# Forget and value units in halves at the start, sums of squares on GpSimd, and tile 0's flips and update at later places

### What does this kernel compute?

```python
def _rmsnorm(x, g):
    r = lax.rsqrt(jnp.mean(x * x, axis=-1, keepdims=True) + EPS)
    return x * r * g

h = _rmsnorm(x, mix_norm)                 # x: 2048 x 1024
u, v, q, f, i, og, gates = _split_cols(h @ w_in, IN_SIZES)
# f (forget) and i (values): 512 columns each, 4 heads of 128
forget = lb + (1.0 - lb) * sigmoid(f)
k = (1.0 - lb) * sigmoid(-f)
# state = decay * state + (decayed k)^T i, over all earlier positions
b = _hgrn2_branch(q, f, i, og, lb, hg_norm_g)
a = _gmlp_branch(gelu(u), gelu(v), ln_g, ln_b, ws, bs)
y = sigmoid(gate_a) * (a @ w_br_gm) + sigmoid(gate_b) * (b @ w_br_hg)
x = x + y @ w_out
x = _rmsnorm(x + conv_ffn(_rmsnorm(x, ffn_norm), ...), final_norm)
```

### What does the change do?

The first halves (four of eight row blocks) of the four forget units and both halves of the first two value units are loaded, split and multiplied ahead of the forget units' second halves. Both token blocks of tile 0's values go to two banks together. ScalarE squares tile 0 in two halves, and GpSimd adds the squares of tiles 0 and 2 (tile 1 and tiles 3 and on stay on VectorE). The warm-up loop goes from 30 to 23 products. On TensorE the first factor broadcast, the sums of tile 1, the bias products, tile 0's key flips and its state update stand at other places in the order; ScalarE loads a table at the start and copies tile 0's first values later. VectorE's queue from the scaling of tile 0 to the first tile of the loop is as before.

```diff
 RAW_TILES = 2
 
 
-WARM = 30
+WARM = 23
 
 
 CHUNKS = (slice(0, KD // 2), slice(KD // 2, KD))
+WHOLE = slice(0, KD)
+
+
+PIECES = [(RES_F + h, CHUNKS[0]) for h in range(NH)]
+PIECES += [(RES_I + n, ks) for n in range(2) for ks in CHUNKS]
+PIECES += [(RES_F + h, CHUNKS[1]) for h in range(NH)]
+PIECES += [(RES_I + n, WHOLE) for n in range(2, NH)]
+N_PIECES = len(PIECES)
+
+
+SIDE_SUMS = (0, 2)
 
 
...
+        def load_piece(i):
+
+            u, ks = PIECES[i]
+            dst, here, _ = place_of(u)
+            if piece_of(u) != i:
+                here = piece_in[i]
+            sp.dma_start(dst[:, ks, :], w_units[u][:, ks, :]).then_inc(here, 16)
+
         sp.dma_start(params[:, :], par).then_inc(par_in, 16)
+        load_piece(0)
         load_first(0)
-        sp.dma_start(raw[0][:, CHUNKS[0], :], w_units[0][:, CHUNKS[0], :]).then_inc(unit0_first, 16)
-        sp.dma_start(raw[0][:, CHUNKS[1], :], w_units[0][:, CHUNKS[1], :]).then_inc(raw_in[0], 16)
+        for i in range(1, 8):
+            load_piece(i)
         load_first(1)
-        for u in range(1, 5):
-            load_unit(u)
+        for i in range(8, 12):
+            load_piece(i)
         consts = ((ident[:, :], ident_in), (gm_w[:, :, :], gm_wt), (lnb_row[:, :], ln_b.broadcast_to([P, NH * P])),
                   (bs_row[:, :], gm_bs.broadcast_to([P, NH * P])), (masks[:, :], masks_in))
         sp.dma_start(*consts[0]).then_inc(ident_here, 16)
-        for u in range(5, RESIDENT):
-            load_unit(u)
+        for i in range(12, N_PIECES):
+            load_piece(i)
         load_x(1)
         for dst, src in consts[1:]:
             sp.dma_start(dst, src).then_inc(consts_in, 16)
...
         po.wait_ge(zeroed, 3)
 
+        adds = [0]
+
+        def add(dst, a, b):
+
+            op = po.tensor_tensor(h_f32[:, dst, :], h_f32[:, a, :], h_f32[:, b, :], ALU.add)
+            adds[0] += 1
+            op.then_inc(half_summed, 1)
+            po.wait_ge(half_summed, adds[0])
+            return op
+
+        for i in range(2):
+            po.wait_ge(half_squared, i + 1)
+            k = 4 * i
+            add(slice(k, k + 2), slice(k, k + 2), slice(k + 2, k + 4))
+            add(k, k, k + 1)
+        po.tensor_tensor(h_f32[:, 0, :], h_f32[:, 0, :], h_f32[:, 4, :], ALU.add).then_inc(sum_made, 1)
+
+        po.wait_ge(sum_made, 1)
         po.wait_ge(consts_in, N_CONST)
         po.memset(gm_w[GM_CHUNK:P, :, 0:GM_CHUNK], 0.0).then_inc(gm_w_cut, 1)
         po.wait_ge(gm_w_cut, 1)
+
+        po.wait_ge(sq_made, 2)
+        add(slice(0, 4), slice(0, 4), slice(4, 8))
+        add(slice(0, 2), slice(0, 2), slice(2, 4))
+        po.tensor_tensor(h_f32[:, 0, :], h_f32[:, 0, :], h_f32[:, 1, :], ALU.add).then_inc(sum_made, 1)
 
     @block.scalar
     def _(act):
...
+        def piece_hi(i):
+
+            u, ks = PIECES[i]
+            src, here, value = place_of(u)
+            act.wait_ge(*((here, value) if piece_of(u) == i else (piece_in[i], 16)))
+            act.activation(res_hi[u][:, ks, :], src[:, ks, :], ACT.Copy).then_inc(hi_made, 1)
+
+        def square_half(i):
+
+            act.activation(h_f32[:, CHUNKS[i], :], x_early[:, CHUNKS[i], :], ACT.Square).then_inc(half_squared, 1)
 
         def behind(m):
 
...
 
         act.wait_ge(par_in, 16)
+        act.activation(scratch[:, 0:1], eps[:, 0:1], ACT.Sqrt)
+        piece_hi(0)
         for k in range(4):
             first_hi(0, k)
-        act.wait_ge(unit0_first, 16)
-        act.activation(res_hi[0][:, CHUNKS[0], :], raw[0][:, CHUNKS[0], :], ACT.Copy).then_inc(first_hi_made, 1)
-        act.wait_ge(raw_in[0], 16)
-        act.activation(res_hi[0][:, CHUNKS[1], :], raw[0][:, CHUNKS[1], :], ACT.Copy).then_inc(hi_made, 1)
+        for i in range(1, 6):
+            piece_hi(i)
+        square_half(0)
+        piece_hi(6)
+        piece_hi(7)
         for k in range(4, KD):
             first_hi(0, k)
-        split_hi(1)
-        split_hi(2)
-        square(0)
-        for u in range(3, 7):
-            split_hi(u)
+        piece_hi(8)
+        piece_hi(9)
+        square_half(1)
+        for i in range(10, N_PIECES):
+            piece_hi(i)
         root(0)
-        split_hi(7)
         first_inverse(0)
         square(1)
         for k in range(KD):
             first_hi(1, k)
         root(1)
-        values(0, 0)
         sigmoids(0, 0)
         sigmoids(0, 1)
         first_inverse(1)
         sigmoids(0, 2)
         sigmoids(0, 3)
+        values(0, 0)
         values(0, 1)
         square(2)
         keys_copy(0, 0)
...
         dve.wait_ge(zeroed, 3)
-        def first_unit(ks, made, lo):
-            dve.wait_ge(made, 1)
-            dve.tensor_tensor(res_lo[0][:, ks, :], raw[0][:, ks, :], res_hi[0][:, ks, :].bitcast(F32), ALU.subtract).then_inc(lo, 1)
-
+        def piece_lo(i):
+
+            u, ks = PIECES[i]
+            dve.wait_ge(hi_made, i + 1)
+            dve.tensor_tensor(res_lo[u][:, ks, :], place_of(u)[0][:, ks, :], res_hi[u][:, ks, :].bitcast(F32),
+                              ALU.subtract).then_inc(lo_made, 1)
+
+        piece_lo(0)
         for k in range(4):
             first_lo(0, k)
-        first_unit(CHUNKS[0], first_hi_made, first_lo_made)
-        first_unit(CHUNKS[1], hi_made, lo_made)
+        for i in range(1, 8):
+            piece_lo(i)
         for k in range(4, KD):
             first_lo(0, k)
-        split_lo(1)
-        split_lo(2)
-        sum_squares(0)
-        split_lo(3)
-        split_lo(4)
+        for i in range(8, N_PIECES):
+            piece_lo(i)
         dve.wait_ge(ident_here, 16)
         first_factors(0)
-        for u in range(5, RESIDENT):
-            split_lo(u)
         for h in range(NH):
             first_scale(0, h)
         sum_squares(1)
...
         for n in range(1, TILES):
             nxt = n + 1 < TILES
-            if nxt:
+            if nxt and n + 1 not in SIDE_SUMS:
                 sum_squares(n + 1)
             if nxt and n > 1:
                 lower_sum(n + 1)
...
         def forget_column(n, h, between=None):
             c = col_f(n, h)
-            b = c % 2 if n else FIRST_BANKS[h]
-            if n:
-                bank_free(c)
-            if n or h:
-                pe.wait_ge(hi_made, RES_F + h + 1)
-            if n == 0 and h == 0:
-
-                hi, lo = res_hi[RES_F], res_lo[RES_F]
-                for k in range(KD):
-                    if k == 0:
-                        pe.wait_ge(first_hi_made, 1)
-                    if k == KD // 2:
-                        pe.wait_ge(hi_made, 1)
+            bank_free(c)
+            three(bank[c % 2][:, 0:T], res_hi[RES_F + h], res_lo[RES_F + h], lambda k: h_hi[:, k, half(n)],
+                  lambda k: h_lo[:, k, half(n)], range(KD),
+                  ready=input_ready(n) if h == 0 else None, between=between).then_inc(col_done, 1)
+
+        def first_column(h, part):
+
+            hi, lo, dst = res_hi[RES_F + h], res_lo[RES_F + h], bank[FIRST_BANKS[h]][:, 0:T]
+            piece = piece_of(RES_F + h, part)
+            ks = range(part * KD // 2, (part + 1) * KD // 2)
+            pe.wait_ge(hi_made, piece + 1)
+            if h == 0:
+                for k in ks:
                     pe.wait_ge(hx_hi_made, k + 1)
-                    pe.matmul(bank[0][:, 0:T], hi[:, k, :], h_hi[:, k, half(0)], start=k == 0, stop=False)
+                    pe.matmul(dst, hi[:, k, :], h_hi[:, k, half(0)], start=k == 0, stop=False)
+                    if k == ks[0]:
+                        pe.wait_ge(lo_made, piece + 1)
+                    pe.matmul(dst, lo[:, k, :], h_hi[:, k, half(0)], start=False, stop=False)
                     pe.wait_ge(hx_lo_made, k + 1)
-                    pe.matmul(bank[0][:, 0:T], hi[:, k, :], h_lo[:, k, half(0)], start=False, stop=False)
-                    if k == 1:
-                        pe.wait_ge(first_lo_made, 1)
-                    if k == KD // 2:
-                        pe.wait_ge(lo_made, RES_F + 1)
-                    for j in range(k + 1) if k == 1 else (k,) if k else ():
-                        mm = pe.matmul(bank[0][:, 0:T], lo[:, j, :], h_hi[:, j, half(0)], start=False, stop=j == KD - 1)
+                    mm = pe.matmul(dst, hi[:, k, :], h_lo[:, k, half(0)], start=False, stop=k == KD - 1)
+            else:
+                mm = three(dst, hi, lo, lambda k: h_hi[:, k, half(0)], lambda k: h_lo[:, k, half(0)], ks,
+                           first=part == 0, last=part == 1, wait_lo=piece + 1)
+            if part:
                 mm.then_inc(col_done, 1)
-                return
-            three(bank[b][:, 0:T], res_hi[RES_F + h], res_lo[RES_F + h], lambda k: h_hi[:, k, half(n)],
-                  lambda k: h_lo[:, k, half(n)], range(KD), wait_lo=RES_F + h + 1,
-                  ready=input_ready(n) if h == 0 else None, between=between).then_inc(col_done, 1)
-
-        def first_values():
-
-            dst = bank[2][:, :]
-            for k in range(KD):
```

(164 more changed lines are left out.)

### Where does the old version spend its time?

How to read it: one execution, slowest core, us unless ns; L and a number is a source line. 1 busy time by engine, 2 the same in 40 slices (tenths; PEclk the granted TensorE clock), 3 DMA queues, 4 the chain that set the end, 5 groups by cost and what they waited for, 6 DMA issues and landing times.

```text
span 569.0 us, 10570 instructions; the slowest of 8 cores (566.9 to 569.0 us)
## 1 busy us (share of the span) xinstructions
PE 559.4 (98%) x4300; PEld 538.6 (95%) x4300; DVE 434.0 (76%) x777; ACT 311.5 (55%) x484; POOL 1.7 (0%) x8
## 2 busy tenths in 40 slices
PE   8999999999999999999999999999999999999995
PEld 8889989898998989989999999999999999999995
DVE  4699996886969385945848788889998888885652
ACT  4785646364553314445347564657776666657541
POOL 1000000000000000000000000000000000000000
PEclk9999999999999999999999999999999999999998
DMA  8962123030300003455323575654786655657741
GB/s 199 299 206 106 37 75 112 1 112 1 112 1 2 1 0 112 137 160 157 119 98 112 184 202 169 176 160 149 202 232 193 190 185 185 184 149 223 225 147 74
DMA packets 27056, 76.61 MB, mean 135 GB/s; under 512 B 2304, under 2 KB 9728, under 8 KB 27008
## 3 DMA queue, kind: packets, MB, share of 16 engines
q1 hardware_dynamic: 27008, 75.94, 44.4%
HBM read 74.88 MB, written 1.05 MB: 133 GB/s over the span
## 4 chain that ended last, share of the span: by engine, by line
PE 89%; DMA 3%; DVE 2%; SPq 2%; ACT 1%; issue 1%; DVEq 0%; ACTq 0%
PE bank L1278 22%; PE bank L1271 22%; PE bank L1272 21%; PE bank L1391 5%; PE bank L1392 5%; PE bank L1393 5%; DMA staged<-w_units 2%; PE bank L1427 2%; DMA raw<-w_units 1%; PE bank L1406 1%; PE bank L1485 1%; PE bank L1487 1%; PE bank L1486 1%; SPq L393 1%; PE bank L1501 1%
## 5 line engine op out<-in xcount | busy, mean ns | idle before, releaser
L767 DVE TENSOR_TENSOR w_lo<-raw,w_hi 128x1024 fp32r<-128x1024 f32 x116 | 141.4, 1222 | 63.3 <-ACT w_hi L447 62.7
L447 ACT ACTIVATE w_hi<-raw 128x1024 fp32r<-128x1024 f32 x116 | 122.5, 1057 | 71.8 <-PE bank L1278 38.6
L1271 PE MATMUL bank<-h_hi,w_hi 128*128 128x258 f32 x528 | 129.6, 283 | 0.0
L1272 PE MATMUL bank<-h_lo,w_hi 128*128 128x258 f32 x528 | 129.3, 282 | 0.0
L1272 PEld LDWEIGHTS bank<-h_lo,w_hi 128*128 128x128 f32 x528 | 99.6, 189 | 0.1
L1271 PEld LDWEIGHTS bank<-h_hi,w_hi 128*128 128x128 f32 x528 | 99.6, 189 | 0.1
L1278 PE MATMUL bank<-h_hi,w_lo 128*128 128x258 f32 x528 | 74.3, 283 | 0.0
L1278 PEld LDWEIGHTS bank<-h_hi,w_lo 128*128 128x128 f32 x528 | 68.0, 189 | 0.0
L1271 PE MATMUL bank<-h_hi,res_hi 128*128 128x256 f32 x248 | 59.1, 281 | 0.4 <-ACT res_hi L447 0.4
L1272 PE MATMUL bank<-h_lo,res_hi 128*128 128x256 f32 x248 | 58.0, 276 | 0.0
L1271 PEld LDWEIGHTS bank<-h_hi,res_hi 128*128 128x128 f32 x248 | 46.6, 188 | 0.7 <-ACT res_hi L447 0.6
(11 more groups left out here) (285 smaller groups left out, 1037.2 us busy)
## 6 DMA issues: line engine op xcount, KB each, us to landing
raw<-w_units SPq DMA_DIRECT2D x118, 512.0 KB, 4.3
x_in<-x_t SPq DMA_DIRECT2D x7, 1024.0 KB, 8.5
staged<-w_units SPq DMA_DIRECT2D x5, 512.0 KB, 12.8
x_early<-x_t SPq DMA_DIRECT2D x2, 512.0 KB, 7.5
out<-fin SPq DMA_DIRECT2D x4, 256.0 KB, 2.4
raw<-w_units SPq DMA_DIRECT2D x2, 256.0 KB, 6.5
masks<-masks_in SPq DMA_DIRECT2D x1, 512.0 KB, 13.0
gm_w<-gm_wt SPq DMA_DIRECT2D x1, 256.0 KB, 15.0
```

The lines of the kernel that those rows point to most:

```text
L447: act.activation(dst[:, :, :], src[:, :, :], ACT.Copy).then_inc(hi_made, 1)
L767: dve.tensor_tensor(lo[:, :, :], place_of(u)[0][:, :, :], hi[:, :, :].bitcast(F32), ALU.subtract).then_inc(lo_made, 1)
L1271: pe.matmul(dst, hi[:, k, :], rhs_hi(k), start=first and n == 0, stop=False)
L1272: pe.matmul(dst, hi[:, k, :], rhs_lo(k), start=False, stop=False)
```

### How fast was the old version?

| what | value |
|---|---|
| device time, median of 3 (lowest to highest) | 570.02 us (569.86 to 570.46) |
| profiled execution, core 1: span | 569.0 us |
| profiled execution: spans of all cores | 566.9 to 569.0 us |
| TensorE (PE) busy | 559.4 us, 98% |
| VectorE (DVE) busy | 434.0 us, 76% |
| ScalarE (ACT) busy | 311.5 us, 55% |
| GpSimd (POOL) busy | 1.7 us |
| granted TensorE clock, mean of each core | 0.995 to 0.997 |
| first product on the first forget unit begins | 9.68 us |
| gap on TensorE before that unit's product with the fifth eighth of x | 1.33 us |

### Did it help?

New time over old: 1.0185, so slower.

The changed kernel took 580.44 us (median of 4 runs, 580.35 to 581.12) against 569.94 us (the kernel before, now also of 4 runs): a ratio of 1.0185, 95% interval 1.0170 to 1.0199, so 10.5 us slower. The forecast was 572.0 us. All eight cores show it: their spans are 576.5 to 578.6 us, where they were 566.9 to 569.0 us. (The device time of an execution is some 1.8 us above its longest span. Executions in which the cores of a die ran at a lower clock throughout are left out of all times and ratios.)

A forecast was written before the change was run, and what follows sets the result against it. TensorE was taken to bound the kernel, with VectorE as full in the reordered stretch. Some 4 us of opening gaps mostly became waits; the loop and a later flip group lost 2 us: 572.0 us, range 570.3 to 573.6.

The forecast's parts named there:

- TensorE bounds the kernel, so early losses stay: From its first product on TensorE hardly idles, so time gained or lost there early should stay to the end.
- The first product begins about 1 us earlier, and some 4 us of gaps go: Opening on TensorE: products begin about 1 us before 9.68 us, the hole before the second half closes; some 4 us.
- VectorE's first scaling still begins near 29.6 us: Scaling of tile 0's forget columns waits for the factor broadcast behind fourteen half units, so VectorE does not move up.
- the first scaling of tile 1 ends near 42.0: VectorE was put about 0.4 us later than before, where this scaling stood at 41.10 us.
- The fourteen half units ahead of it: Products ahead of tile 0's factor broadcast: 1.36 us each from near 9 us, with a little delay, ending at 28.6.
- A loop between the engines: Tile 1: late bias products delay VectorE, so the fourth column begins about 48.6 us, not 47.05; values end 2 us later.
- GpSimd's sums relieve VectorE only off this path, or later: Sums of squares given to GpSimd were taken to bring no relief on the path through tile 1's columns.
- the 2.5 expected: Forecast for the kernel before with only bias products late: fourth column near 49.6 us, kernel 572.5 us, clock kept.

The follow-up runs named there:

- the kernel that lost 4.9 us: Changed kernel with tile 2's sum on VectorE, bias products behind tile 1's first forget column, flips, sums and update as before: 575.28 us, ratio 1.0086.

### Why the prediction failed

The forecast was 572.0 us, 2 us slower; the kernel took 580.44 us, 10.5 us slower. The loss has two parts of like size, and the forecast saw less than half of one. With only the bias products moved late, the kernel before took 575.39 us, a ratio of 1.0100 (1.0085 to 1.0116). With the late bias products, GpSimd's sum of tile 2 and the later flips and update undone, which keeps the new opening and a late factor broadcast of tile 1, it took 575.28 us, 1.0086 (1.0057 to 1.0114). The two together, with the sum of squares of tile 2 on GpSimd and the later flips, make 1.0185. The main cause common to both: TensorE's new order does late what VectorE waits for, VectorE's chain stretches, TensorE waits for it for 2.1 us and for 5.4 us, and behind the long wait on every core, behind the short one on most, it runs at half its clock.

Point by point:

- *TensorE bounds the kernel, so early losses stay.* Right: the end of tile 1's values came 9.6 us later, and so did the end of the span.
- *The first product begins about 1 us earlier, and some 4 us of gaps go, most of it into waits for VectorE.* Right in kind, a little large: in the profiled core the first product came at 8.55 us instead of 9.68, and the last product of tile 0's values ended at 33.5 us instead of 36.5, 3.0 us earlier. Of these, 2.05 us became the wait for tile 1's sum. In other executions single cores waited 1.8 to 2.4 us for the first half of x and began at 9.6 to 10.4 us. What failed is that the waits took more than the gain.
- *VectorE's first scaling still begins near 29.6 us, and the first scaling of tile 1 ends near 42.0.* This step failed by 1.6 and 1.3 us: they came at 31.21 and 43.33 us. VectorE stood idle 2.67 us for the factor broadcast. The fourteen half units ahead of it, put down to end at 28.6 us, ended at 30.3: they took 1.36 us each only where nothing held them up, and the sum's products (0.6 us) and a 0.5 us wait for GpSimd's sum of tile 0 stood among them.
- *A loop between the engines: the bias products wait for a column, VectorE for them, the fourth column for VectorE, to about 48.6 us.* The mechanism was right: in the kernel before with only the bias products moved late, VectorE stood 4.12 us for them and TensorE 2.7 us for VectorE. The size was not: the column began at 53.12 us. Of the 4.5 us more, 1.7 are there when the bias products end (47.3 us against 45.6), and 2.8 are the next point.
- *GpSimd's sums relieve VectorE only off this path, or later.* The step that failed is what was left out beside it: that they could slow VectorE was put at nothing. They ran beside VectorE's instructions on this very path and stretched three of them from 1.39 to 4.22 us together. With tile 2's sum back on VectorE, they were back at 1.38 us, and the ratio was 1.0133 (1.0115 to 1.0152).
- *Left out altogether: the clock.* The sum priced a wait by its length. With the 5.4 us wait the granted clock was 0.50 from 52.5 to 59.3 us, and the column and four flips took 3.2 us more than at full clock. With the wait filled by products that nobody reads, the clock stayed at 1.00, and the stretch took 3.69 us instead of 6.58; the whole kernel took 578.89 us, a ratio of 1.0166 (1.0150 to 1.0182), so the slowest core kept little of it. Waits of 1.8 to 2.7 us were mostly followed by 3.4 us at half clock too. With the late bias products alone, that parts spans of 572.0 to 572.6 us from 571.3 to 571.8, so it is the smaller part of why they cost 5.7 us and not the 2.5 expected; another is 0.7 to 0.8 us that TensorE waited there for tile 1's factors.

The profiled core adds up. The fourth column begins 6.07 us later (53.12 against 47.05 us); the column and the flips behind it lose 2.77 + 0.41 us to the clock; one flip group, 0.44 us, now falls behind the column. That is 9.7 us, where 9.6 were measured.

What stays open: the kernels do not tell apart the later factor broadcast of tile 0, GpSimd's sum of tile 0, the order of the halves, and tile 1's factor broadcast inside its second column, for which VectorE stood 0.8 to 2.0 us on every core of the kernel that lost 4.9 us. With the bias products early and tile 2's sum on VectorE the ratio was still 1.0115 (1.0090 to 1.0140), so more than half of the loss lies among these and the later flips. The parts do not simply add either: their 4.9 and 5.7 us leave nothing for GpSimd's sum of tile 2, which gave 2.8 us back when undone (1.0182 to 1.0133) where the bias products were late. That they overlap in the same wait is an argument from the traces; no run shows it.

### What carries over to other kernels?

Before work is moved on the fullest engine, list what each other engine waits for from it, and keep those small products early: here a 0.89 us group moved behind a column that waits for its reader cost 5.7 us. Price a wait of TensorE not by its length alone but with the half-clock stretch that can follow it, and read the granted clock on every core, since the slowest of eight sets the time. Before work is given to GpSimd, look at what VectorE does at that time: beside GpSimd's additions it took 2.8 us more for three instructions on the path that TensorE waits for.

### What did the runs show of the hardware?

- Waits of TensorE and the clock, counted over the cores of all profiles. Waits of 1.8 to 2.4 us before the first product: the granted clock fell to 0.50 (the lower of its two levels, 1.2 of 2.4 GHz) behind all eight of them; behind those of up to 1.4 us never. Waits of 2.1 us for tile 1's sum, with products behind them that wait for the parts of x one by one: on 41 of 48 cores; with at most 1.2 us at that place on five of 23 (one core, which had waited 4.2 us just before, left aside). Waits of 2.6 to 2.7 us before the fourth column or the flips ahead of it: on 11 of 16. Of 3.3 to 3.5 us: on seven of eight. Of 5.2 to 5.4 us: on all 16. So the length alone does not say whether a core pays.
- GpSimd beside VectorE. Three VectorE instructions took 1.75, 1.30 and 1.17 us beside GpSimd's additions and 0.41, 0.29 and 0.69 without; one took 2.39 us instead of 0.49. All four read only SBUF tiles. The bias add and a scaling, which read a bank and one SBUF tile, kept their 0.69 and 0.41 us beside GpSimd. GpSimd's 1024- and 512-element additions together took 3.70 us, against 1.22 and 0.69 us for the same on VectorE.
- The first half of x, queued behind half a weight unit, let the first product start between 8.0 and 10.4 us, over the cores of all profiles with 23 warm-up products; their loop ended between 7.8 and 9.4 us, so it covers only the early case.
